# Thirty-two bytes between the column slices of a matmul operand

## What was changed

The step from one slice of `h_hi` and `h_lo` to the next grows from 256 to 264 elements, 1,024 to 1,056 bytes; the eight elements after each slice are not used. Each tensor grows by 256 bytes per partition, and all tensors allocated after them move by 256 or 512 bytes.

```diff
+H_STEP = S + 8
...
         h_at = nc.sbuf_base
-        h_hi = sb("h_hi", KD * S, F32R)
-        h_lo = sb("h_lo", KD * S, F32R)
+        h_hi = sb("h_hi", KD * H_STEP, F32R)
+        h_lo = sb("h_lo", KD * H_STEP, F32R)
         g_hi = sb("g_hi", KD * S, F32R)
         g_lo = sb("g_lo", KD * S, F32R)
...
-        h_hi, h_lo, g_hi, g_lo = (x[:, :].rearrange("p (k s) -> p k s", s=S) for x in (h_hi, h_lo, g_hi, g_lo))
+        h_hi, h_lo = (x[:, :].rearrange("p (k s) -> p k s", s=H_STEP)[:, :, 0:S] for x in (h_hi, h_lo))
+        g_hi, g_lo = (x[:, :].rearrange("p (k s) -> p k s", s=S) for x in (g_hi, g_lo))
```

## The program it belongs to

```python
h = rmsnorm(x, attn_norm[i])
proj = h @ w_in[i]                       # first block: attention and retention inputs
...
h = rmsnorm(x, ffn_norm[i])
u = causal_dwconv(h @ w_up[i], conv_w[i], conv_b[i])
x = x + (jax.nn.gelu(u) * (h @ w_gate[i])) @ w_down[i]
g = jax.nn.sigmoid(rmsnorm(x, ple_norm[i]) @ w_ple_gate[i])
...
parts = split_cols(rmsnorm_2(x, norm1_g[l]) @ w_in[l])    # second block
...
x = x + merged @ w_out[l]
x = x + hier_moe(rmsnorm_2(x, norm2_g[l]), ...)
```

## Where the time went without the edit

| | |
|---|---|
| Time, median of 3 (range) | 863.76 us (863.66 to 877.26) |
| The profiled execution's own time / its span | 862.2 us / 860.4 us |
| Granted TensorE clock, mean | 0.996 |
| TensorE matmul (PE) | busy 834.9 us, 97% of the span, 6,301 matmuls |
| Weight loads (PEld) | busy 747.9 us, 87% |
| VectorE / ScalarE / GpSimd | busy 58% / 54% / 55% |
| Chain that ended last | PE 87%, of it line 1161 73%; VectorE 7%; ScalarE 3% |

### Its profile

One profiled execution on the slowest core, in us unless ns is written; L12 is line 12 of the kernel. 1 busy time (PEld: TensorE's weight loads), 2 busy tenths in 40 slices (PEclk: granted clock), 3 DMA queues, 4 the chain that ended last, 5 costly groups with the idle time before them and its releaser, 6 DMA issues.

```text
span 860.4 us, 16331 instructions
## 1 busy us (share of the span) xinstructions
PE 834.9 (97%) x6301; PEld 747.9 (87%) x6301; DVE 496.0 (58%) x994; ACT 467.7 (54%) x739; POOL 475.5 (55%) x372
## 2 busy tenths in 40 slices
PE   8999999999999999889999999999999999999995
PEld 7998888999999998679998998999889888888883
DVE  3832434772221327653597725344477699999983
ACT  5434646644544556763557433334455578878763
POOL 5996585989989887677854433256878000000000
PEclk9999999999999999999999999999999999999998
DMA  8664244445555553454632221233545689999931
GB/s 325 212 215 171 98 147 172 158 185 195 199 191 195 179 182 134 147 179 141 215 116 99 100 100 51 100 100 102 190 147 195 246 305 370 353 370 347 391 112 49
DMA packets 24141, 160.98 MB, mean 187 GB/s; under 512 B 3200, under 2 KB 3728, under 8 KB 5392
## 3 DMA queue, kind: packets, MB, share of 16 engines
q1 hardware_dynamic: 21456, 154.67, 49.4%
q10 hardware_dynamic: 2624, 5.44, 1.9%
HBM read 157.62 MB, written 1.05 MB: 184 GB/s over the span
## 4 chain that ended last, share of the span: by engine, by line
PE 87%; DVE 7%; ACT 3%; issue 1%; DMA 1%; POOL 1%; SPq 0%; DVEq 0%; ACTq 0%
PE bank L1161 73%; PE bank L1696 3%; PE bank L1908 1%; PE bank L2025 1%; DMA raw<-weights_dram 1%; DVE work L2486 1%; DVE bank L2546 1%; POOL w_lo L589 1%; PE bank L1259 1%; PE bank L1321 1%; PE bank L1356 1%; PE bank L1307 0%; DVE best L2545 0%; PE bank L1725 0%; ACT w_hi L630 0%
## 5 line engine op out<-in xcount | busy, mean ns | idle before, releaser
L589 POOL TENSOR_TENSOR w_lo<-raw,w_hi 128x512 fp32r<-128x512 f32 x368 | 475.3, 1327 | 187.0 <-ACT w_hi L630 186.8
L1161 PE MATMUL bank<-h_hi,w_hi 128*128 128x256 f32 x864 | 249.9, 289 | 1.9 <-DVE h_lo L2124 1.4
L1161 PE MATMUL bank<-h_lo,w_hi 128*128 128x256 f32 x864 | 244.4, 283 | 0.0
L1161 PE MATMUL bank<-h_hi,w_lo 128*128 128x256 f32 x864 | 244.3, 283 | 0.0
L630 ACT ACTIVATE w_hi<-raw 128x1024 fp32r<-128x1024 f32 x184 | 188.1, 1058 | 84.0 <-PE bank L1161 49.8
L1161 PEld LDWEIGHTS bank<-h_hi,w_hi 128*128 128x128 f32 x864 | 165.4, 191 | 6.3 <-issue 1.7
L1161 PEld LDWEIGHTS bank<-h_lo,w_hi 128*128 128x128 f32 x864 | 165.5, 192 | 0.3
L1161 PEld LDWEIGHTS bank<-h_hi,w_lo 128*128 128x128 f32 x864 | 165.5, 192 | 0.0
L1161 PE MATMUL bank<-w_hi,g_hi 128*128 128x512 f32 x208 | 81.7, 393 | 0.0
L1161 PE MATMUL bank<-w_hi,g_lo 128*128 128x512 f32 x208 | 81.1, 390 | 0.0
L1161 PE MATMUL bank<-w_lo,g_hi 128*128 128x512 f32 x208 | 81.0, 390 | 0.0
(11 more groups left out here) (401 smaller groups left out, 1361.5 us busy)
## 6 DMA issues: line engine op xcount, KB each, us to landing
raw<-weights_dram SPq DMA_DIRECT2D x119, 1024.0 KB, 4.8
spare<-weights_dram SPq DMA_DIRECT2D x18, 1024.0 KB, 6.3
tok<-weights_dram SPq DMA_DIRECT2D x9, 1024.0 KB, 6.5
x_sb<-x_dram SPq DMA_DIRECT2D x2, 512.0 KB, 4.4
work<-final_norm_dram ACTq DMA_DIRECT2D x2, 512.0 KB, 4.8
work<-work ACTq DMA_DIRECT2D x8, 128.0 KB, 4.5
work<-constants_dram ACTq DMA_DIRECT2D x1, 640.0 KB, 5.2
con<-constants_dram ACTq DMA_DIRECT2D x1, 520.0 KB, 3.9
```

The costliest lines, as they stand in the source:

```text
L589: ins = nc.gpsimd.tensor_tensor(w_lo[:, part], raw[:, part], w_hi[:, part].bitcast(F32), ALU.subtract)
L1161: ins = mm(dst, a, b, start=start and n == 0, stop=stop and n == 2, skip_group_check=True)
```

## Measured

Run time stayed within half a per cent, down by 0.28%.

| | before | changed |
|---|---|---|
| Time, median of 17 runs each | 862.94 us | 860.65 us |
| Ratio, changed to before (95% interval) | | 0.9972 (0.9965 to 0.998) |
| The profiled execution's own time / its span | 862.2 / 860.4 us | 860.84 / 859.0 us |
| Granted TensorE clock, mean | 0.996 | 0.996 |

The change wins 2.3 us, 0.3%: small, but outside the noise. Columns: operation, shapes, count | busy us, mean ns | idle before.

A forecast was written before the change was run, and what follows sets the result against it. The prediction took TensorE, busy for 97% of the span, to bound the stages touched. Its sum was 2,592 matmuls x 0 ns, so 863.6 us, with a range of 856 to 868 us.

The forecast's parts named there:

- No measurable change, the time inside 856 to 868 us: Whole kernel: 863.6 us forecast, as TensorE bounds the stages touched; chance of within 2% 0.88.
- The 13 ns beyond the columns as a fixed price of the instruction: Feature products, line 1161: of 120.0 ns per step about 107 ns are columns, some 13 ns a fixed instruction price.
- At most 5 ns that hang on the weight tile beside the slice: Same matmuls: 24-column weight tiles step at 115 ns; winning those 5 ns everywhere would save 13 us, giving 851 us.
- 2,592 x 0 ns: The likeliest sum: 2,592 matmuls in three groups that stream padded slices of h, each step unchanged.
- Odd slices that pay 13 ns once more: Strongest slower case: odd slices start at odd multiples of 32 bytes, 1,296 x 13 ns = 17 us, giving 881 us.

The follow-up runs named there:

- TensorE alone: Whole computation left out: after one load only TensorE runs, 72 matmuls per layout of slices and weight tiles; layout of before 120.0 ns per step, slices skewed 118.3 ns.

## Review

### Why the prediction was right or wrong

**The main cause.** TensorE's step between the starts of two matmuls depends on how the slice that streams and the weight tiles that are loaded stand to each other in SBUF, modulo 256 bytes (with TensorE alone, slices moved on by 256 or 512 bytes each kept 120.0 ns). Before the change all slices and tiles stood alike modulo 256 bytes, and the feature products, in which a slice of h streams past a weight tile, ran in a fixed rhythm of 120.0 ns. The skew of 32 bytes per slice breaks that rhythm: 24 steps then took 118.3 ns each, 3.8 us less in all. It is not the skew as such: with no skew and all of h begun 32 bytes further on, most steps were 116.7 ns and the kernel took 858.32 us (0.9949 of before); with the weight tiles moved along by the same 32 bytes they were 120.0 ns again and the time 862.91 us (1.0003). With TensorE alone at work, the layouts of before and after gave the same 120.0 and 118.3 ns.

**No measurable change, the time inside 856 to 868 us.** The forecast was 863.6 us, the measurement 860.65 us against 862.94 us: inside the range, but the change is a gain of 0.28% (0.20 to 0.35%), not nothing. That the range held is partly luck: it rested on a step that does not depend on addresses, and the same effect with all of h begun 192 bytes further on brought 856.69 us, the edge of the range.

**The 13 ns beyond the columns as a fixed price of the instruction.** This step failed. It was argued from that part being as large at 512 columns as at 256, since two reads in each other's way should cost more with more columns. The runs showed otherwise: with TensorE alone, 256, 384 and 512 columns took 120.0, 173.3 and 226.7 ns, so the part is as large at each, and yet in layouts with 256 columns and 128-column tiles it ranged from 7 ns (113.3 less 106.7 ns) to 13 ns with addresses alone. A loss that is paid once per matmul can still come from two reads that meet, though no run shows how they meet: at the granted clock of 1.00, that is 2.4 GHz, 120.0 ns are 288 periods, 256 + 32, and the 226.7 ns of 512 columns are 544, 512 + 32.

**At most 5 ns that hang on the weight tile beside the slice.** The right suspect, seen in the 24-column tiles that stepped at 115 ns, and nearly the right size: the best layout with 128 columns won 6.7 ns per step. But a narrow tile gives no upper bound: with 24-column tiles and TensorE alone the step still went with the addresses, 113.3 or 116.6 ns. The forecast then gave it a weight of zero in the sum. The term of 2,592 x 0 ns was in fact 1.5 ns per step on average (3.8 us over 2,531 steps). The skewed slices stand at eight distances from the tiles, 0 to 224 bytes modulo 256; each held constant gave 113.3 to 120.0 ns, 117.8 ns on average. That the skew's 118.3 ns come from mixing them is likely, but not shown: a skew of 64 bytes missed the mean of its four distances, 118.3 ns instead of 117.5 ns.

**What the sum left out.** The token products hold a slice of h and stream 512 weight columns. The forecast counted only the matmuls in which h streams. The skew took the held slices out of their rhythm as well, there to the worse: from 227 ns to 233 ns in one product, 1.4 us more over 370 steps in all. With 3.8 us won, that leaves 2.4 us, next to the 2.3 us between the medians.

**Odd slices that pay 13 ns once more.** Not seen. Slices at an odd multiple of 32 bytes were no class of their own: constant shifts of 32, 96, 160 and 224 bytes gave 116.7, 120.0, 117.3 and 118.3 ns.

**The two reads.** The Trainium skill, "TensorE: Matmul & The Clock Gate", section "Step-by-step: what each phase is for", says that TensorE has two independent SBUF read ports and that loading the next tile's weights takes no read bandwidth from the running matmul. Here the two reads are not without effect on each other: moving one of them by 32 bytes changed the step from 120.0 to 116.7 ns, and moving the other along brought it back. The Trainium skill, in the section "Back-to-back issue gap" of the same page, has N / 2.4 + 2.5 ns for an isolated matmul, 109 ns for 256 columns and 216 ns for 512. No stream of the 256-column feature products here settled at it; the best settled layout came to 113.3 ns.

**What stays open.** Which weight tile meets which slice, and how long such a meeting holds, was not found: in chains where slice and tile moved on together by 32 bytes, for three choices of the tile that goes with a slice, none stayed at 120 ns. Nor is it known what decides on entry which rhythm a stretch takes.

### What to carry to other kernels

Where matmuls follow each other in a steady rhythm, read the step between their starts to the nanosecond; if it is above the price per column taken from two column counts, the addresses of streamed and held operand are worth a try, and a constant offset of one of them is simpler than a skew. Try several offsets modulo 256 bytes, and look at all products that share the tensor: the same offset that sped up the products that stream h slowed down those that hold it. A layout measured with TensorE alone gives the steps that are possible, not the one that a kernel with pauses falls into.

### What the runs showed of the hardware that was not expected

The same addresses have more than one rhythm: with h 192 bytes on, stretches of 113.3 ns and of 117.9 ns stood in one trace, both at a granted clock of 1.00. The width of the weight tile counts, but not evenly: in the layout of before, with TensorE alone, tiles of 24, 64 and 80 columns gave 113.3 ns, of 32 columns 117.8 ns, of 96 columns 115.8 ns, of 128 columns 120.0 ns. With 24-column tiles the skew of 32 bytes made the step longer, 116.6 ns instead of 113.3 ns. Nor are 32 bytes special: with TensorE alone a skew of 4 bytes per slice already broke the rhythm of 120.0 ns, to 119.2 ns.
